# Hybrid streaming encoder on eight cores: the order of attention's products and of the weight splits around it

## The chip, the cores and the metric

One Trainium2 chip, all 8 cores, one program on each. A core has five engines: TensorE (PE) multiplies matrices, VectorE (DVE), ScalarE (ACT) and GpSimd (POOL) work elementwise, and SyncE (SP) issues the loads. Each engine takes its own queue in order; semaphores tie the queues together. The time is the device time of the slowest core in microseconds, as the median of several runs.

## The reference

Two layers over 16 meta tokens and 1024 tokens of width 1024, in float32. Layer 0 mixes by a gated linear recurrence (HGRN2) with 8 heads of 128, layer 1 by sliding-window attention with 16 query heads on 4 key/value heads, sinks and a relative bias. Every mixer and every feed-forward network (SwiGLU, width 2816) is followed by a normalisation of the residual:

```python
for layer in range(DEPTH):
    if layer < N_A:
        mix = hgrn2_mixer(h, w_in_a[layer], lb_all[layer], gnorm_a[layer], w_out_a[layer])
    else:
        mix = swa_sink_mixer(h, w_q_b[j], k_sh, v_sh, sinks_b[j], w_out_b[j], bias_meta, bias_band, band_mask)
    h = layer_norm(ALPHA * h + mix, ln_gain[layer, 0], ln_bias[layer, 0])
    h = layer_norm(ALPHA * h + swiglu(h, w_ffn_in[layer], w_ffn_out[layer]),
                   ln_gain[layer, 1], ln_bias[layer, 1])
    if layer == N_A - 1:
        k_flat, v_flat = jnp.split(h @ w_kv, 2, axis=-1)
return h[:, N_META:]
```

Attention in layer 1 takes queries from `h @ w_q`, logits `q k + bias`, a softmax with one more logit in the denominator (the sink), the product with the values, and `@ w_out`.

## The kernel before

**Rows and cores.** Each core owns 128 tokens (tile 0, the own rows) and also computes 80 side rows (tile 1: the 64 tokens ahead of its own, and the 16 meta tokens), which its attention needs as keys and values. No core waits for another. All weights are streamed from HBM by every core, in 192 units of 128 x 1024 float32 (512 KB); with 28 tiles of history tokens and the two row tiles the stream has 222 units.

**Precision by splits.** A product is made in three matmuls in a rounded format: each operand is split into a high and a low half. For every unit ScalarE writes the high half (`split_hi`, L537, the activation at L553), then VectorE subtracts it from the raw tile (`split_lo`, L555, L562), or GpSimd does for the units that `lo_on_gpsimd` (L275) names (`split_pool`, L572). TensorE waits for the low half (`wait_split`). A split of a 128 x 1024 unit takes ScalarE about 1.05 us, VectorE 1.2 and GpSimd 2.4.

**The stream.** SP issues the loads in the order of the units (`stream`, L501). The raw tiles form a ring (`RAW_STAGES`, L245) that grows at four points: 5 buffers, 6 from the feed-forward network of layer 0, 8 from unit ("ob", 0, 1) of attention (the two buffers that held the side rows' residual and input, free once the side rows are normalised, `n_lo[1] >= 4`), and more behind. SP waits for the low half of the buffer's former unit, and then issues. As SP takes them in order, one late buffer holds up every load behind it. Unit 142, ("qb", 1, 2), and unit 148, ("ob", 0, 0), share raw5; 143 and 149, ("ob", 1, 0), share raw0.

**Order of the splits.** `product_blocks` (L144) writes the order of the products, from which the order of the units and the place of each split weight follow. `split_points` (L292) lists named points with the greatest number of units that are split there, and a unit is split at the first point at which its place is free and the number allows. Each engine's program calls `split_hi`, `split_lo` or `split_pool` at those points between its other work, so a point is a place in three queues. The numbers are written by hand.

**The mixer** runs over 2 groups of 4 heads. A group ends with 9 blocks ("i", g, t), in each of which TensorE makes a product of 24 matmuls, a decay product (L793) that waits for VectorE's LGL (L1163), the products of one level, and a state product.

**Behind the mixer** (`out_a_*`, L1337 and L1347): for the own rows (t = 0) and then the side rows (t = 1), VectorE makes the group norm (`out_vector`, L1097), TensorE transposes, ScalarE and VectorE split the result into YH and YL (L861, L1134), which the output product waits for. The residual's norm comes next.

**Attention** (`attn_tensor` and the rest from L1818): query product 0 (24 matmuls on bank 0), query product 1 without its last unit, values of the own rows, keys of heads 0 and 1, scores of head batches 0 and 1, keys of the other heads, the last query unit, values of the side rows; then transposes of the probabilities, products with the values, and the output product, batch by batch. Inside the second query product, `between` puts the transposes of the first four query tiles (`q_turn(0)`, behind its first unit, needs ScalarE's evacuation `queries()`), and those of the normalised side rows (behind its third unit). On ScalarE the order is: splits, `queries()`, splits, `queries_turned(0)`, the norm of the side rows, evacuations of values and keys, and the exponentials.

**The last network** (`ffn_*`, layer 1) runs 11 steps of an "in" product (24 matmuls) and an "out" product (12 matmuls), each with its hidden rows' split. It ends in the last norm, whose gains and biases GpSimd loads (`rows(3)`).

Of the kernel before, what the change touches and what calls it, by code (L numbers as in the profile page):

```python
# [25 lines left out]
P = 128  # L26
# [9 lines left out]
HIST = 7  # L36
# [107 lines left out]
def product_blocks():  # L144
# [35 lines left out]
    for name in [("values", 0), ("keys", 0), ("keys", 1)]:  # L180
        panel(name, [("kv", k) for k in range(4)])
    panel(("qb", 1, 1), [("qb", 1, 3)])
    panel(("values", 1), [("kv", k) for k in range(4)])
# [61 lines left out]
RAW_STAGES = [(0, RAW), (UNIT_NO[WEIGHTS[N_MIXER]], RAW_EXTRA), (UNIT_NO[("ob", 0, 1)], RAW_SIDE),  # L245
# [25 lines left out]
POOL_ATTENTION = [1, 1, 0, 0, 1, 1, 1, 1, 1, 1, 1, 1]  # L271
# [20 lines left out]
def split_points():  # L292
# [25 lines left out]
    def ffn(layer, after_turn, after_in):  # L318
        for s, (j, t) in enumerate(STEPS[layer]):
            if layer == 1 and s > 1:  # L320
                points.append((("turn", layer, j, t), DONE[("in", layer, j, t)] - 2, 2 if s == 2 else after_turn))
            if layer == 1 and s > 0:
                after(("in", layer, j, t), 2 if s == 2 else after_in)
# [21 lines left out]
    ffn(1, 3, 3)  # L345
    return points
# [17 lines left out]
def trunk(nc, A, out):  # L364
    ctx = ExitStack()
    with ctx:
# [730 lines left out]
        def out_vector(dve, g, tiles=(0, 1)):  # L1097

            for t in tiles:
# [9 lines left out]
                if g > 0:  # L1109
# [4 lines left out]
                    .then_inc(o_chain, 1)  # L1114
                dve.wait_ge(o_chain, e + 3)
# [430 lines left out]
        def ffn_tensor(pe, layer, norm):  # L1546
# [13 lines left out]
            def out(s, between=None, wide=None):  # L1560
# [13 lines left out]
                for w in units:  # L1574
# [60 lines left out]
        def ffn_scalar(act, layer, norm):  # L1635
# [41 lines left out]
            else:  # L1677
# [13 lines left out]
                for s, (j, t) in enumerate(steps[3:], 3):  # L1691
# [3 lines left out]
                    split_hi(act, ("in", layer, j, t))  # L1695
                hidden(len(steps) - 1)
            if layer == 0:
# [4 lines left out]
                split_hi(act, ("rows1", 0))  # L1702
                norm_scalar(act, 1, 0, ACC[0])

        def ffn_vector(dve, layer, norm):
# [49 lines left out]
            else:  # L1755
# [21 lines left out]
                for s, (j, t) in enumerate(steps[3:], 3):  # L1777
# [3 lines left out]
                    split_lo(dve, ("in", layer, j, t))  # L1781
                hidden(len(steps) - 1)
            if layer == 0:
# [8 lines left out]
                norm_split_vector(dve, 1, 0, ACC[0], lambda: split_lo(dve, ("rows1", 1)))  # L1792
                split_lo(dve, ("out", 0, FG - 1, 1))
# [18 lines left out]
        OT = [3, 2]  # L1812

# [4 lines left out]
        def attn_tensor(pe):  # L1818
# [25 lines left out]
            def values_of(t):  # L1844

                n = ROWS[t]
                to = bank[2][0:n, 2 * P * t:2 * P * (t + 1)]
# [56 lines left out]
            def out_b(b, hf):  # L1904
                if b == 0:
# [26 lines left out]
            turn(1)  # L1932
# [19 lines left out]
        def attn_scalar(act):  # L1952
# [13 lines left out]
            def values_of(t):  # L1966
                n = ROWS[t]
                act.wait_ge(gemm, DONE[("values", t)])
                nc.scalar.activation(VV[t][0:n, :], bank[2][0:n, 2 * P * t:2 * P * (t + 1)], ACT.Copy).then_inc(a_vev, 1)
# [25 lines left out]
            split_hi(act, ("rows1", 1))  # L1995
# [5 lines left out]
            split_hi(act, ("queries", 2))  # L2001
# [5 lines left out]
            norm_scalar(act, 1, 1, ACC[1])  # L2007
# [326 lines left out]
```

## Time and profile before

| | us |
|---|---|
| three runs | 682.09, 682.39, 682.46 |
| the profiled execution | 679.32 |
| its span on the slowest core, core 3 | 677.7 |
| spans of the other cores | 667.7 to 676.6 |
| TensorE busy on core 3 | 663.0 (98%) |
| VectorE, ScalarE, GpSimd busy | 463.3, 358.9, 121.5 |
| bytes read from HBM | 124.5 MB |

The span runs from the first to the last instruction of a core. The profiled execution's own time is 1.6 us longer than its longest span. A busy share of 98% says that TensorE's queue is nearly always full; what is left is the few stretches in which it waits, and how fast its clock runs. The granted clock is a share of full speed.

### The profile page before, as it was taken

Reading aid. Unit: us, or ns where it says so; the run is one execution under the profiler, and the core shown is the slowest. Engines: PE = TensorE matmul, PEld = TensorE weight load, DVE = VectorE, ACT = ScalarE, POOL = GpSimd, SP = SyncE. Lnnn points to the kernel's source line nnn. Section 1 sums busy time; section 2 is a strip of 40 time slices with the busy share of each in tenths; the row PEclk is TensorE's granted clock in tenths of the full one; section 3 lists DMA queues with packets and bytes.
Section 4 is the critical chain, followed back from the end, with each engine's and each line's share of the span. In section 5 each row is a group of like instructions: output and inputs, shape, how many; then the busy total and the mean of one; then the engine's idle time right before and its main releaser. Section 6 shows DMA issues by size and latency. Waiting matters only on the chain.

```text
span 677.7 us, 10974 instructions; the slowest of 8 cores (667.7 to 677.7 us)
## 1 busy us (share of the span) xinstructions
PE 663.0 (98%) x3464; PEld 552.8 (82%) x3464; DVE 463.3 (68%) x635; ACT 358.9 (53%) x522; POOL 121.5 (18%) x91
## 2 busy tenths in 40 slices
PE   8999999999999999999999999999999999999995
PEld 6898878888988888887777988899978778888884
DVE  4643577772933658767974777777676769887785
ACT  4742475545441666646523555554345685576661
POOL 0205520000452500003404000000008540000000
PEclk9999999999999999999999999999999999888887
DMA  8972499934631512248656997787723969999960
GB/s 239 263 200 93 142 176 104 205 98 125 197 115 52 178 50 63 94 156 267 211 194 189 271 290 223 226 254 211 215 90 106 285 232 230 346 332 319 344 228 32
DMA packets 35735, 129.54 MB, mean 191 GB/s; under 512 B 4080, under 2 KB 4288, under 8 KB 35680
## 3 DMA queue, kind: packets, MB, share of 16 engines
q1 hardware_dynamic: 32256, 116.73, 55.3%
q0 software_dynamic: 3008, 11.62, 9.3%
q10 hardware_dynamic: 416, 0.50, 0.3%
q8 instruction: 30, 0.49, 0.3%
q14 instruction: 25, 0.20, 0.1%
HBM read 124.50 MB, written 4.33 MB: 190 GB/s over the span
## 4 chain that ended last, share of the span: by engine, by line
PE 89%; DVE 4%; DMA 3%; issue 2%; ACT 1%; POOL 0%; DVEq 0%; SPq 0%; ACTq 0%; POOLq 0%
PE bank L591 15%; PE bank L593 15%; PE bank L592 15%; PE bank L1478 9%; PE bank L1581 5%; PE bank L1582 5%; PE bank L1583 5%; PE bank L1479 4%; PE bank L728 4%; PE bank L729 2%; PE bank L671 2%; PE bank L824 2%; DMA raw<-in_weights 1%; DMA side_raw<-in_weights 1%; DVE WL L562 1%
## 5 line engine op out<-in xcount | busy, mean ns | idle before, releaser
L562 DVE TENSOR_TENSOR WL<-raw,WH 128x1024 fp32r<-128x1024 f32 x134 | 163.9, 1272 | 47.9 <-ACT WH L553 47.8
L553 ACT ACTIVATE WH<-raw 128x1024 fp32r<-128x1024 f32 x146 | 145.8, 1050 | 16.8 <-DMA raw<-in_weights 14.0
L591 PE MATMUL bank<-WH,XRH 128*128 128x512 f32 x224 | 90.0, 402 | 0.0
L592 PE MATMUL bank<-WL,XRH 128*128 128x512 f32 x224 | 88.8, 396 | 0.0
L593 PE MATMUL bank<-WH,XRL 128*128 128x512 f32 x224 | 88.7, 396 | 0.0
L1478 PE MATMUL bank<-XB,WH 128*128 128x416 f32 x288 | 87.3, 368 | 0.0
L591 PE MATMUL bank<-WH,XB 128*128 128x512 f32 (+1 forms) x200 | 83.8, 419 | 1.2 <-DVE WL L562 0.9
L593 PE MATMUL bank<-WH,XB 128*128 128x512 f32 (+1 forms) x200 | 81.8, 409 | 0.0
L592 PE MATMUL bank<-WL,XB 128*128 128x512 f32 (+1 forms) x200 | 81.7, 409 | 0.0
L562 DVE TENSOR_TENSOR XRL<-raw,XRH 128x1024 fp32r<-128x1024 f32 x28 | 39.3, 1408 | 60.8 <-ACT XRH L553 60.8
L1479 PE MATMUL bank<-XB,WL 128*128 128x208 f32 x288 | 74.3, 258 | 0.0
L1479 PEld LDWEIGHTS bank<-XB,WL 128*128 128x128 f32 x288 | 55.0, 191 | 0.4
L1478 PEld LDWEIGHTS bank<-XB,WH 128*128 128x128 f32 x288 | 54.1, 188 | 1.2
L1581 PE MATMUL bank<-WH,HWH 128*128 128x512 f32 (+1 forms) x132 | 54.4, 412 | 0.0
L1582 PE MATMUL bank<-WL,HWH 128*128 128x512 f32 (+1 forms) x132 | 53.8, 407 | 0.0
L1583 PE MATMUL bank<-WH,HWL 128*128 128x512 f32 (+1 forms) x132 | 53.7, 407 | 0.0
L1419 POOL TENSOR_TENSOR stat<-stat,minus_half 128x1 f32<-128x1 f32 (+1 forms) x6 | 6.0, 994 | 261.1 <-DVE stat L1394 261.1
L593 PEld LDWEIGHTS bank<-WH,XRL 128*128 128x128 f32 x224 | 42.2, 188 | 10.2
L592 PEld LDWEIGHTS bank<-WL,XRH 128*128 128x128 f32 x224 | 42.2, 189 | 9.5
L591 PEld LDWEIGHTS bank<-WH,XRH 128*128 128x128 f32 x224 | 42.2, 189 | 9.4
L591 PEld LDWEIGHTS bank<-WH,XB 128*128 128x128 f32 (+1 forms) x200 | 38.1, 190 | 12.6 <-issue 3.3
L593 PEld LDWEIGHTS bank<-WH,XB 128*128 128x128 f32 (+1 forms) x200 | 38.0, 190 | 10.7
(239 smaller groups left out, 1218.2 us busy)
## 6 DMA issues: line engine op xcount, KB each, us to landing
raw<-in_weights SPq DMA_DIRECT2D x146, 512.0 KB, 6.4
raw<-in_hist SPq DMA_DIRECT2D x28, 512.0 KB, 5.5
raw_late<-in_weights SPq DMA_DIRECT2D x18, 512.0 KB, 17.8
bias_raw<-in_weights SPq DMA_DIRECT2D x12, 512.0 KB, 19.1
bias_scratch<-AO POOLq DMA_DIRECT2D x1, 3712.0 KB, 41.3
out_raw<-in_weights SPq DMA_DIRECT2D x6, 512.0 KB, 18.3
R<-in_weights SPq DMA_DIRECT2D x5, 512.0 KB, 18.9
side_raw<-in_weights SPq DMA_DIRECT2D x5, 512.0 KB, 19.1
```

The costliest lines, as they stand in the source:

```text
L553: nc.scalar.activation(hi, raw_of(u), ACT.Copy).then_inc(hi_done, 1)
L562: nc.vector.tensor_tensor(lo, raw_of(u), hi.bitcast(F32), ALU.subtract)\
L591: nc.tensor.matmul(to, sh, wh, start=one, stop=False)
L592: nc.tensor.matmul(to, sh, wl, start=False, stop=False)
L593: m = nc.tensor.matmul(to, sl, wh, start=False, stop=end)
L671: m = nc.tensor.matmul(bank[2][:, cols], FH[:, c, cols], VH[k % 2][:, cols], start=k == 0 and a == 0, stop=k == HIST - 1 and a == GROUP - ...
L728: nc.tensor.matmul(to[:, 0:2 * BOTH], WH[at][:, cols], XB[:, k, :], start=k == 0, stop=False)
L1478: nc.tensor.matmul(bank[m][:, 0:2 * BOTH], WH[at][:, cols], XB[:, k, :], start=k == 0, stop=False)
L1479: return nc.tensor.matmul(bank[m][:, 0:BOTH], WL[at][:, cols], XB[:, k, 0:BOTH], start=False, stop=k == KT - 1)
L1581: nc.tensor.matmul(to, sh, wh, start=j == 0 and k == 0, stop=False)
L1582: nc.tensor.matmul(to, sh, wl, start=False, stop=False)
L1583: m = nc.tensor.matmul(to, sl, wh, start=False, stop=j == FG - 1 and k == 1)
```

## The change

It reorders; the arithmetic and the number of instructions stay. In the mixer, the third of the units that were split in block 7 of each group is split in block 8. Behind the mixer, the own rows' YL is made inside the side rows' group norm, and one unit's split moves from point ("oa", 1, 0, 0) to ("oa", 1, 1, 0). In attention the products come as: keys 0, last query unit, scores 0 and 1, values 0, keys 1, transposes, values 1; the side rows' transposes stand behind the first unit of the second query product; values 1 use bank 6; split points around it have new numbers and places. The two side buffers join the ring at unit ("ob", 1, 2). Unit ("ob", 0, 1) is split low by VectorE. In the last step of the last network the two last units are split and waited for one by one. The last norm's gains and biases are loaded once 220 high halves are made.

```diff
@@ product_blocks @@
-    for name in [("values", 0), ("keys", 0), ("keys", 1)]:
+    panel(("keys", 0), [("kv", k) for k in range(4)])
+    panel(("qb", 1, 1), [("qb", 1, 3)])
+    for name in [("values", 0), ("keys", 1), ("values", 1)]:
         panel(name, [("kv", k) for k in range(4)])
-    panel(("qb", 1, 1), [("qb", 1, 3)])
-    panel(("values", 1), [("kv", k) for k in range(4)])
@@ the ring @@
-(UNIT_NO[("ob", 0, 1)], RAW_SIDE),
+(UNIT_NO[("ob", 1, 2)], RAW_SIDE),
-POOL_ATTENTION = [1, 1, 0, 0, 1, 1, 1, 1, 1, 1, 1, 1]
+POOL_ATTENTION = [1, 1, 0, 0, 1, 1, 0, 1, 1, 1, 1, 1]
@@ split_points @@
                 after((part, g, t), 2 if (part, g, t) == ("i", NG - 1, I_TILES[-1]) or part == "f" and t == F_HIST[-1]
-                      else None)
+                      or part == "i" and t == I_TILES[HIST - 1] else None)
-    after(("oa", 1, 0, 0), 3)
-    after(("oa", 1, 1, 0), 2)
+    after(("oa", 1, 0, 0), 2)
+    after(("oa", 1, 1, 0), 3)
-    for n in range(2):
-        points.append((("rows1", n), DONE[("out", 0, FG - 1, 1)], 1))
-    after(("out", 0, FG - 1, 1), 1)
+    for n, most in enumerate([1, 3]):
+        points.append((("rows1", n), DONE[("out", 0, FG - 1, 1)], most))
+    after(("out", 0, FG - 1, 1), 2)
     for n in range(3):
-        points.append((("queries", n), DONE[("qb", 0)], [1, 5, 0][n]))
-    after(("qb", 1, 0), 2)
+        points.append((("queries", n), DONE[("qb", 1, 0)], [3, 1, 0][n]))
+    after(("keys", 0), 2)
     for b in range(BATCHES):
-        points.append((("batch", b), DONE[("values", 1)], [2, 1, 2, 1][b]))
+        points.append((("batch", b), DONE[("values", 1)], [3, 0, 1, 1][b]))
@@ out_vector @@
+                if between and t == 1:
+                    between()
@@ out_a_vector @@
-            out_vector(dve, NG - 1)
-            out_split_vector(dve, NG - 1, [0])
+            out_vector(dve, NG - 1, lambda: out_split_vector(dve, NG - 1, [0]))
@@ ffn_tensor, out @@
+                late = layer == 1 and j == FG - 1
+                for w in units[:1] if late else units:
                     wait_split(pe, UNIT_NO[w])
                 for i, (k, f) in enumerate(order):
+                    if late and i == 1:
+                        wait_split(pe, UNIT_NO[units[1]])
@@ ffn_scalar, end of layer 0 @@
                 split_hi(act, ("rows1", 0))
+                split_hi(act, ("rows1", 1))
                 norm_scalar(act, 1, 0, ACC[0])
@@ ffn_vector, end of layer 0 @@
                 split_lo(dve, ("rows1", 0))
-                norm_split_vector(dve, 1, 0, ACC[0], lambda: split_lo(dve, ("rows1", 1)))
-                split_lo(dve, ("out", 0, FG - 1, 1))
+                norm_split_half(dve, 1, 0, ACC[0], 0)
+                norm_split_half(dve, 1, 0, ACC[0], 1)
@@ attn_tensor @@
             product(pe, ("qb", 1, 0), XH[0][:, 0:6], XL[0][:, 0:6], P, bank[1][:, :], True, False,
-                    between={1: lambda: q_turn(0), 3: lambda: norm_tensor(pe, 1, 1, ACC[1])})
-            values_of(0)
+                    between={1: lambda: (q_turn(0), norm_tensor(pe, 1, 1, ACC[1]))})
             pe.wait_ge(n_lo[1], 4)
             keys(0)
+            product(pe, ("qb", 1, 1), XH[0][:, 6:], XL[0][:, 6:], P, bank[1][:, :], False, True)
             scores(0)
             scores(1)
+            values_of(0)
             keys(1)
-            product(pe, ("qb", 1, 1), XH[0][:, 6:], XL[0][:, 6:], P, bank[1][:, :], False, True)
-            values_of(1)
             turn(0)
             pe.wait_ge(a_kev, 2)
             q_turn(1)
+            values_of(1)
@@ attn_scalar @@
-            split_hi(act, ("rows1", 1))
             split_hi(act, ("out", 0, FG - 1, 1))
             split_hi(act, ("queries", 0))
             queries()
             nc.scalar.activation(alpha_ident[:, :], ident, ACT.Copy, scale=ALPHA).then_inc(a_al, 1)
             split_hi(act, ("queries", 1))
-            split_hi(act, ("queries", 2))
+            norm_scalar(act, 1, 1, ACC[1])
             queries_turned(0)
@@ attn_vector @@
             norm_stats(dve, 1, 1)
-            split_lo(dve, ("queries", 0))
+            split_lo(dve, ("rows1", 1))
             norm_rows(dve, 1, 1)
+            split_lo(dve, ("out", 0, FG - 1, 1))
+            norm_split_vector(dve, 1, 1, ACC[1])
             split_lo(dve, ("queries", 1))
             split_lo(dve, ("queries", 2))
-            norm_split_vector(dve, 1, 1, ACC[1])
@@ later_gpsimd @@
-            def rows_second():
+            def rows_last():
                 rows_used(2)
+                pool.wait_ge(hi_done, len(UNITS) - 2)
                 rows(3)
```

By these points ScalarE splits units 142 to 144 ahead of the own rows' norm (before: 142 and 143 behind it), then 145 and 146, then 147, 148 and 149 ahead of `queries()` (before: 144 ahead of it, 145 to 149 behind it), then 150.

## Rows read from the trace of the kernel before

**Rows 1.** View of all cores: span and mean granted clock of the slowest core

```profile
core 3: 677.7 us, clock 0.968
```

**Rows 2.** Windows, core 3: length, busy of five engines, clock, DMA, GB/s

```profile
500.00:555.00 55.00, 53.20 (x332) 41.50 (x331) 37.39 (x66) 34.31 (x76) 30.85 (x15) 1.00 0.65 200
571.00:640.00 69.00, 69.00 (x271) 57.25 (x270) 56.58 (x59) 43.92 (x55) 0.00 (x0) 0.81 0.99 327
```

**Rows 3.** Waits of TensorE on core 3: total us, times, longest

```profile
PE bank L591 <- DVE YL L1134: 1.2, 1, 1.2
PE bank L1869 <- ACT KA L1964: 0.8, 1, 0.8
```

**Rows 4.** Timeline, core 3, last blocks of group 0: start, us, engine, line

```profile
144.34 0.40 PE L592 MATMUL bank<-WL,XRH 128*128 128x512 f32 x1
144.58 0.39 PE L593 MATMUL bank<-WH,XRL 128*128 128x512 f32 x1
145.43 0.47 PE L793 MATMUL bank<-LGH,later_r 128*128 128x512 f32 x1 [0.46 <-DVE LGL L1163]
153.37 1.03 PE L837 MATMUL bank<-QS,KP 128*80 128x128 f32 x8
...
150.32 0.43 DVE L1077 TENSOR_TENSOR PM<-PM,MP 128x256 f32<-128x256 f32 x1 [0.17 <-DVE MP L1064]
```

**Rows 5.** Timeline of core 3 behind the mixer

```profile
319.06 0.60 ACT L861 ACTIVATE YH<-bank 128x512 fp32r<-128x512 f32 x1 [0.44 <-PE bank L705]
...
320.57 0.68 DVE L1134 TENSOR_TENSOR YL<-bank,YH 128x512 fp32r<-128x512 f32 x1
327.71 0.69 DVE L1374 SCALAR_TENSOR_TENSOR R<-R,bank 128x512 f32<-128x512 f32 x1
...
331.97 0.63 PE L1427 MATMUL bank<-const,R 128*128 128x128 f32 x4 [0.20 <-DVE R L1411]
```

**Rows 6.** Timeline of core 3 ahead of attention: VectorE, SP's queue, TensorE

```profile
507.89 1.23 DVE L562 TENSOR_TENSOR WL<-raw,WH 128x1024 fp32r<-128x1024 f32 x1 [2.36 <-ACT WH L553]
509.64 0.67 DVE L1374 SCALAR_TENSOR_TENSOR R<-R,bank 80x512 f32<-80x512 f32 x1
513.01 1.95 DVE L1405 SCALAR_TENSOR_TENSOR R<-R,stat,gainB 80x512 f32<-80x512 f32 x2
...
509.19 0.33 SPq L527 DMA_DIRECT2D raw<-in_weights  x1
...
514.23 0.60 PE L1824 MATMUL bank<-const,QK 128*128 128x128 f32 x4
536.99 0.65 PE L1899 MATMUL bank<-PT,VV 128*64 128x256 f32 x4
```

**Rows 7.** Loads issued at 509.19, 511.46, 470.00, 521.29: KB, us to landing

```profile
raw<-in_weights SPq DMA_DIRECT2D x1, 512.0 KB, 3.9
...
raw<-in_weights SPq DMA_DIRECT2D x1, 512.0 KB, 4.4
...
raw<-in_weights SPq DMA_DIRECT2D x1, 512.0 KB, 4.7
...
side_raw<-in_weights SPq DMA_DIRECT2D x1, 512.0 KB, 7.1
```

**Rows 8.** Core 0: a window behind its own rows' wait, and that wait

```profile
323.30:326.70 3.40, 3.40 (x10) 2.58 (x9) 3.40 (x2) 1.77 (x3) 2.16 (x1) 0.50 0.39 112
...
PE bank L591 <- DVE YL L1134: 2.0, 1, 2.0
```

**Rows 9.** Timeline of core 3 at the end: last output products and VectorE

```profile
666.37 0.43 PE L1582 MATMUL bank<-WL,HWH 128*128 128x512 f32 x1
666.63 0.43 PE L1583 MATMUL bank<-WH,HWL 128*128 128x512 f32 x1
666.91 0.52 PE L1581 MATMUL bank<-WH,HWH 128*128 128x512 f32 x1
...
666.13 0.42 DVE L1712 TENSOR_TENSOR HWL<-bank,HWH 128x256 fp32r<-128x256 f32 x1 [1.35 <-ACT HWH L1644]
```

More of the change, by code:

```diff
@@ L240 @@
 FREE_AT.update({u: LAST_USE[BEFORE[u]] if u in BEFORE else 0 for u in UNITS if u[0] == "x"})
-RAW_STAGES = [(0, RAW), (UNIT_NO[WEIGHTS[N_MIXER]], RAW_EXTRA), (UNIT_NO[("ob", 0, 1)], RAW_SIDE),
+RAW_STAGES = [(0, RAW), (UNIT_NO[WEIGHTS[N_MIXER]], RAW_EXTRA), (UNIT_NO[("ob", 1, 2)], RAW_SIDE),
               (UNIT_NO[("in", 1, 1, 0)], RAW_BIAS), (UNIT_NO[("in", 1, 2, 0)], RAW_OUT + 2 * FFN_ONLY)]
@@ L320, in ffn @@
             if layer == 1 and s > 1:
-                points.append((("turn", layer, j, t), DONE[("in", layer, j, t)] - 2, 2 if s == 2 else after_turn))
-            if layer == 1 and s > 0:
+                points.append((("turn", layer, j, t), DONE[("in", layer, j, t)] - 2,
+                               2 if s == 2 else 1 if j == FG - 1 else after_turn))
+            if layer == 1 and 0 < s < len(STEPS[1]) - 1:
                 after(("in", layer, j, t), 2 if s == 2 else after_in)
@@ L345, in split_points @@
     ffn(1, 3, 3)
+    points.append((("last", 0), DONE[("in", 1, FG - 1, 0)], 1))
     return points
@@ L1095, in cross_vector, with out_vector @@
                                     ALU.mult).then_inc(x_op, 1)
-        def out_vector(dve, g, tiles=(0, 1)):
-            for t in tiles:
+        def out_vector(dve, g, between=None):
+            for t in range(2):
                 n, e = ROWS[t], 3 * (g * 2 + t)
@@ L1573, in out @@
                     order = [(k, f) for f in range(2) for k in range(2)]
-                for w in units:
+                late = layer == 1 and j == FG - 1
+                for w in units[:1] if late else units:
                     wait_split(pe, UNIT_NO[w])
                 for i, (k, f) in enumerate(order):
+                    if late and i == 1:
+                        wait_split(pe, UNIT_NO[units[1]])
                     at = PLACE[units[k]]
@@ L1690, in ffn_scalar @@
                 split_hi(act, ("in", 1, 2, 0))
-                for s, (j, t) in enumerate(steps[3:], 3):
+                for s, (j, t) in enumerate(steps[3:-1], 3):
                     hidden(s - 1)
@@ L1695, in ffn_scalar @@
                     split_hi(act, ("in", layer, j, t))
+                hidden(len(steps) - 2)
+                split_hi(act, ("turn", layer, FG - 1, 0))
+                silu(len(steps) - 1)
+                split_hi(act, ("last", 0))
                 hidden(len(steps) - 1)
@@ L1776, in ffn_vector @@
                 split_lo(dve, ("in", 1, 2, 0))
-                for s, (j, t) in enumerate(steps[3:], 3):
+                for s, (j, t) in enumerate(steps[3:-1], 3):
                     hidden(s - 1)
@@ L1781, in ffn_vector @@
                     split_lo(dve, ("in", layer, j, t))
+                hidden(len(steps) - 2)
+                product_of(len(steps) - 1)
+                split_lo(dve, ("turn", layer, FG - 1, 0))
                 hidden(len(steps) - 1)
+                split_lo(dve, ("last", 0))
             if layer == 0:
@@ L1812, in trunk @@
         OT = [3, 2]
+        VT = [2, 6]
         def by_kv(tile, par):
@@ L1846, in values_of @@
                 n = ROWS[t]
-                to = bank[2][0:n, 2 * P * t:2 * P * (t + 1)]
+                if t == 1:
+                    pe.wait_ge(a_lg, 1)
+                to = bank[VT[t]][0:n, 0:2 * P]
                 for i, (w, _) in enumerate(dict(BLOCKS)[("values", t)]):
@@ L1968, in values_of @@
                 act.wait_ge(gemm, DONE[("values", t)])
-                nc.scalar.activation(VV[t][0:n, :], bank[2][0:n, 2 * P * t:2 * P * (t + 1)], ACT.Copy).then_inc(a_vev, 1)
+                nc.scalar.activation(VV[t][0:n, :], bank[VT[t]][0:n, 0:2 * P], ACT.Copy).then_inc(a_vev, 1)
             def exps(b):
@@ L2006, in attn_scalar @@
             m.then_inc(a_snk, 1)
-            norm_scalar(act, 1, 1, ACC[1])
-            values_of(0)
+            split_hi(act, ("queries", 2))
             keys(0)
-            split_hi(act, ("qb", 1, 0))
+            split_hi(act, ("keys", 0))
             exps(0)
@@ L2015, in attn_scalar @@
             queries_turned(1)
+            values_of(0)
             values_of(1)
@@ L2188, in later_gpsimd @@
             ffn_splits(0)
-            split_pool(pool, ("out", 0, FG - 1, 1))
-            split_pool(pool, ("queries", 0))
+            split_pool(pool, ("rows1", 1))
             norm_gpsimd(pool, 1, 1)
             rows_ready(pool, 1, 1)
-            split_pool(pool, ("queries", 1))
+            split_pool(pool, ("queries", 0))
             rows(2)
             rows_used(1)
-            split_pool(pool, ("queries", 2))
-            split_pool(pool, ("qb", 1, 0))
+            split_pool(pool, ("keys", 0))
             split_pool(pool, ("batch", 0))
@@ L2205, in later_gpsimd @@
             split_pool(pool, ("ob", 1, 2))
-            rows_second()
+            rows_last()
             norm_gpsimd(pool, 3, 0)
```

5 lines of the change are left out of this document (2 added, 3 removed).

## The prediction

> **What bounds the kernel now.** First the view of all cores: the run's time is that of its slowest core, core 3 with a span of 677.7 us, at a mean granted clock of 0.968 [rows 1]. The stage windows say where the difference arises: from 571 us on core 3 is granted 0.81, and in that stretch TensorE is busy all of the time (69.00 of 69.00 us) [rows 2]. So on the slowest core it is TensorE in every stage, and the weight stream is not what ends last. What a change is worth is what it takes from or adds to TensorE's idle time on core 3. The list of TensorE's waits is short: 1.2 us for the own rows' low half behind the mixer (YL) and 0.8 for the keys' evacuation in attention [rows 3]; in all TensorE is idle for 1.8 us between 500 and 555, 53.20 of 55.00 busy [rows 2], the rest of it ahead of the transposes of the softmax. The timeline adds two stalls in front of the decay product of the last block but one of each group [rows 4].
>
> **Split moved on in each group.** Matmuls start 0.24 us apart (144.34 to 144.58), the next at 145.43 instead of 144.81, so 0.61 us is lost and the next start is 0.08 late as well, on the queue's restart [rows 4]. VectorE is behind: in that block it makes three splits, each of 1.2 us as the one in [rows 6]. One of them goes to the next block. Everything behind it on VectorE comes 1.2 us earlier, more than 0.69. What is late next? In the next block VectorE ended at 150.75 and TensorE wanted its result at 153.37, or 0.69 sooner now; 1.2 us fits. The buffer raw3 is refilled some 6 us later on SP's queue, and its new unit is used 20 us after that. Two groups: -1.4 us (bounds -1.4 and 0).
>
> **Own rows.** ScalarE's high half ends at 319.66, but VectorE's low half starts only at 320.57, behind the side rows' norm; it moves ahead of that, to 319.77, 0.8 us sooner [rows 5]. That isn't the gain: 10 us on, TensorE already waits 0.20 us for the norm's rows (331.97), and these hang on VectorE, which still has four splits to make. VectorE itself gains the 0.20 us in which it waited for GpSimd, and 0.22 us that it waited for TensorE ahead of the multiply-add at 327.71. So TensorE's stall moves from one place to the other, and -0.4 us is left (bounds 0 and -0.8). The split moved from one point to the next there is on an engine with room: 0.
>
> **Attention, the cover.** With keys, then the last query unit, ahead of the scores, the scores' wait for the evacuated keys has 6 matmuls of 0.23 us over it; with values 0 and keys 1 behind the scores, softmax has those 48 matmuls over it; turn 1 has values 1 between. All three waits go: 1.8 us [rows 2], and with a late restart behind each (0.08 to 0.2 us) 2.3 us.
>
> **Attention, what it costs.** Here I follow one weight, ("ob",0,0), number 148. Its raw buffer (raw5) is freed when VectorE has made the low half of number 142. Before, that was at 507.89 to 509.12, and SP issued the load at 509.19 [rows 6]. In the new order 142's low half stands behind norm_stats of the side rows. These took 3.37 us (from 509.64 to the split's next neighbour at 513.01); they now start when the own rows' second low half is through, 507.55, and end 510.92. The split ends 512.14, the load is issued at 512.2. The load took 3.9 us [rows 7], so it lands at 516.1. Before, nobody minded: its high half was behind the queries' evacuation on ScalarE. Now ScalarE has numbers 147, 148 and 149 ("queries", 0) ahead of the evacuation, and its queue is in order. 148's high half runs 516.3 to 517.3. Then 149, issued 0.45 us behind 148: by its own row 4.4 us, hence 517.0; by the row of a load issued close behind another in a full queue 7.1, hence 519.8; I take the row between, 4.7 for one issued 1.14 us behind its neighbour, which with 0.45 instead is 5.4, hence 518.1 [rows 7]. 149's high half runs 518.2 to 519.3, evacuation 519.2 to 519.8 (0.60 us, as the tile of the same form in [rows 5]), TensorE's query transposes 519.95. TensorE reaches them at 514.23 as before [rows 6], so it stands still for 5.7 us (bounds 4.5 and 7.4). It could not do other work: the wait is in its own queue, and queued behind it are the side rows' transposes, the other two query units, keys and scores. Those rows are made on VectorE long before its end, so the stall covers their wait.
>
> The Trainium skill (DMA: Bandwidth & Descriptors, on the cost of one DMA) has about 2.0 us fixed plus bytes over 436 GB/s, 3.2 us for 512 KB as an estimate; the row has 3.9, and the row is used. By the page's figure the stall would be 0.7 us shorter.
>
> From there to the first product with the values (attend 0) the work is that of before in another order, so the shift is the stall less the cover, 5.7 - 2.3 = +3.4 us (bounds +2.2 and +5.1): attend 0 at 540.4 in place of 536.99 [rows 6].
>
> **The clock.** Core 0 shows what a long stall does: it waited 2.0 us for YL, and from 323.30 to 326.70 its granted clock was 0.50, the level of 1.2 GHz, with matmuls of 0.43 us in place of 0.23 [rows 8]. 3.4 us at that rate lose 1.6 us. Core 3's shorter waits in attention, none over 0.8, left it at 1.00 [rows 2, 3]. A stall of 5.7 us is nearly three times the one that brought the clock down, so I add +1.6 us (bounds 0, if the fall lies wholly inside the stall, and +3.2, twice core 0's). The Trainium skill agrees (TensorE: Matmul & The Clock Gate, Part 1: an idle TensorE is taken to 1.2 GHz, and a busy one comes back to 2.4).
>
> **The edits that cost nothing.** Side buffers later in the ring: the loads no longer wait for the side rows, they come earlier, and nobody waited for them. ("ob",0,1)'s low half to VectorE, which in "queries", 1 waits anyway: 0. One more split ahead of attended(1) on ScalarE, 0.95 us: the exponentials behind it had 0.68 us of idle, and TensorE has the first output product in between: 0 (at worst +0.3). Final gains and biases loaded behind 220 high halves, about 657 us, and wanted at 672: 0 for core 3. **The tail:** with the splits of the last unit apart, the last one starts on VectorE behind the hidden rows' low half (666.13, holding 0.33), runs to 667.7, and TensorE, which began at 666.91, wants it from its fourth matmul, 667.7: +0.1 us (0 to +0.3) [rows 9]. Cores at 1.00 gain about a microsecond there, but they aren't the last.
>
> **Sum.** -1.4 - 0.4 + 3.4 + 1.6 = +3.2 us by 571 us. If the clock falls to 0.81 at the same moment, that work is done at 0.263 us a matmul in place of 0.233 (0.26 by 666.37 to 666.63 [rows 9]), so 3.2 becomes 3.6; the tail makes 3.7. The profiled execution took 679.32 us (span 677.7 and 1.6 around it), the three runs have a median of 682.39, 3.1 above it. I put the difference on the median: 682.39 + 3.7 = 686.1 us.
>
> **Rivals.**
> *The stall stays, the clock doesn't fall.* For it: core 0's fall began behind its wait, at 323.3; here it may come and go while TensorE stands still, and then nothing is lost. Against: core 0's outlasted the wait by 4 us. -1.8 + 3.4 = 1.6, times 1.13, and 0.1: 684.3 us.
> *Other side: the buffer chain doesn't bind.* One mechanism: 148 and 149 are in their buffers when ScalarE comes to them. For it: the load's landing is a DMA's, and those before 148 were never late; loads lie idle for microseconds in front of most splits. Against: the issue is tied to 142's low half, and 509.12 to 509.19 shows the tie [rows 6]. Then only cover and the two mixer edits are left: -1.4 - 0.4 - 2.3 = -4.1, times 1.13, and 0.1: 677.9 us. It decides where the stall is under 4.1 us with the clock up, that is where the queries are evacuated before 518.2.
> *Near that point:* 149 lands by 4.4 us after issue and the clock stays: stall 4.6, -1.8 - 2.3 + 4.6 = +0.5, times 1.13, and 0.1: 683.1, no change that can be told.
> *Contended loads.* The 7.1 us of [rows 7] for 149, stall 7.4, and clock low for twice as long: -1.8 + 5.1 + 3.2 = 6.5, times 1.13: 689.8 us.
>
> **Numbers.** Forecast 0.60, clock stays 0.14, chain doesn't bind 0.14, near the point 0.07, contended 0.05. About 0.2%, 1.4 us, is what can be told from no change here. Slower by more: 0.60 + 0.05 + 0.12 = 0.77; within: 0.07 and 0.02 of the second case, 0.09; faster 0.14. The likeliest case's own range is 683.9 to 688.5. To leave out no more than the other side and a sliver above: 681.2 to 689.6.
>
> **What the profile after would show.** Right: a wait of TensorE for QK (released by ScalarE) of 4.5 to 7.4 us near 513 us; ScalarE idle until a load of raw lands ahead of it; granted clock 0.50 for some microseconds behind; no wait for LGL near 144 and 292 us; YL's wait down to about 0.3 us but that for the norm's rows up to about 0.9; no wait for KA, none before the turns. Wrong: a QK wait under 4 us, or the slowest core at another place than core 2 or 3, where the tail and the stream would count.

## The result, and the profile after it

The changed kernel takes 688.25 us (median of 6 runs, 685.10 to 704.37); the kernel before, run beside it, takes 682.42. The ratio is 1.007, 95% interval 1.0054 to 1.0085, that is 3.7 to 5.8 us slower. The forecast was +3.7 (686.1 us), the lower end of that. Here and in the table of the experiments the medians are of all runs, while the ratios with an interval leave out runs in which one of the chip's two dies ran longer at a lower clock; on the chip of after_again, pool_later, evac_pool and old_tail every run was of that kind.

All cores of the profiled execution of the changed kernel (687.94 us), span and mean granted clock, which answers to [rows 1]:

```profile
core 0: 683.2 us, clock 0.965
core 1: 686.3 us, clock 0.962
...
core 3: 683.2 us, clock 0.964
core 4: 674.0 us, clock 0.989
core 5: 669.2 us, clock 0.996
core 6: 685.2 us, clock 0.961
...
```

A mean of 0.96 to 0.97 belongs to a core that is at 0.81 for the last 100 us. In the profile before these were cores 2 and 3, here they are three pairs, in other executions other pairs, and on one chip none. The time is that of the slowest core at that level. So I compare cores of one level, and the accounts below go by core 3, which has it in both profiles.

TensorE's waits on core 1 (us in total, times, longest), against [rows 3]:

```profile
PE bank L1840 <- ACT QK L1974: 6.9, 1, 6.9
PE bank L593 <- DVE WL L564: 2.2, 2, 1.6
...
PE bank L1901 <- DVE PR L2090: 1.4, 1, 1.4
PE bank L1430 <- DVE R L1414: 0.5, 1, 0.5
PE bank L593 <- DVE YL L1138: 0.4, 1, 0.4
```

The first line is the forecast stall ahead of q_turn(0); it is 5.6 us on core 3, and 4.1 to 6.9 us over the eight cores. On each core it is as long, to 0.1 us, as the load of 149 takes from issue to landing, so it is this load that makes the cores differ. The waits for KA and for LGL are gone; YL's is 0.4 and the norm's rows (L1430) took over 0.5. The line of L1901 I had not forecast: TensorE waits 1.4 us for the products of over_total(2), on every core. The second line lies at the start of the kernel, where core 3 waits 1.6 us (0.9 before); so does a wait of 1.8 us for SQ that both kernels have and that the prediction's list of waits leaves out.

The timeline of core 3 around the stall (start, us, engine, line, in brackets the idle time before it and who ended it), which answers to [rows 6]:

```profile
508.00 1.04 ACT L555 ACTIVATE WH<-raw 128x1024 fp32r<-128x1024 f32 x1
509.37 1.22 DVE L564 TENSOR_TENSOR WL<-raw,WH 128x1024 fp32r<-128x1024 f32 x1
510.67 5.25 SPq L529 DMA_DIRECT2D raw<-in_weights  x5
515.57 1.06 ACT L555 ACTIVATE WH<-raw 128x1024 fp32r<-128x1024 f32 x1 [6.54 <-DMA raw<-in_weights]
516.83 1.06 ACT L555 ACTIVATE WH<-raw 128x1024 fp32r<-128x1024 f32 x1 [0.20 <-DMA raw<-in_weights]
517.80 0.58 ACT L1974 ACTIVATE QK<-bank 128x512 f32<-128x512 f32 x1
518.52 1.09 PE L1840 MATMUL bank<-const,QK 128*128 128x128 f32 x4 [5.61 <-ACT QK L1974]
540.64 0.65 PE L1918 MATMUL bank<-PT,VV 128*64 128x256 f32 x4
```

This is the chain of the prediction, link by link: the low half of 142 ends at 510.59, SP's queue moves 0.08 us later, ScalarE stands idle for 6.54 us with 147 done, splits 148 and 149 as they land, evacuates the queries, and TensorE goes on. The last row is attend 0.

Windows of core 3 (length, five busy times, clock, DMA share, GB/s), the first from the clock's own record of the fall:

```profile
515.54:522.36 6.82, 3.84 (x17) 3.48 (x18) 1.54 (x3) 5.49 (x12) 6.82 (x4) 0.50 0.73 265
522.36:530.00 7.64, 7.64 (x56) 6.52 (x54) 2.39 (x4) 2.24 (x3) 2.56 (x4) 1.00 0.90 263
571.00:576.50 5.50, 5.50 (x26) 4.47 (x25) 5.16 (x6) 4.63 (x6) 0.00 (x0) 1.00 0.97 266
576.60:580.00 3.40, 3.40 (x15) 2.80 (x15) 3.40 (x5) 2.47 (x5) 0.00 (x0) 0.81 0.98 282
```

The granted clock went to 0.50, the level of 1.2 GHz, while TensorE stood still, and stayed there for 3.8 us of work. The fall to 0.81 comes at 576.6, not at 571 as in [rows 2]: it moved along with the work.

And the place of the second stall, core 3:

```profile
547.99 2.38 POOL L574 TENSOR_TENSOR WL<-raw,WH 128x1024 fp32r<-128x1024 f32 x1
548.17 3.02 DVE L2090 TENSOR_SCALAR PR<-PR,sm 128x208 f32<-128x208 f32 x4
550.63 0.30 PE L1901 MATMUL bank<-const,PR 128*128 128x128 f32 x1 [1.36 <-DVE PR L2090]
```

Four products that need 1.04 us (in pool_later below) take 3.02. The first takes 2.31 us and ends 0.1 us behind GpSimd's subtract (550.37); the other three take 0.32 each, one started every 0.24 us, and the last ends 0.8 us behind the subtract. It is so on all eight cores.

Where core 3's +5.5 us of span (677.7 to 683.2) came from, by these marks of TensorE, of the kernel before

```profile
507.10 0.39 PE L591 MATMUL bank<-WH,XB 128*128 128x512 f32 x1
557.97 0.81 PE L748 MATMUL bank<-const 128*128 128x256 f32 x3
669.89 0.43 PE L1583 MATMUL bank<-WH,HWL 128*128 128x512 f32 x1
```

and of the changed one

```profile
505.82 0.39 PE L593 MATMUL bank<-WH,XB 128*128 128x512 f32 x1
563.36 0.59 PE L750 MATMUL bank<-const 128*128 128x256 f32 x2
675.40 0.43 PE L1589 MATMUL bank<-WH,HWL 128*128 128x512 f32 x1
```

(first product of the queries; end of attention; last product), with the transposes and attend 0 from above and [rows 6]:

| stretch | before | after | difference |
|---|---|---|---|
| start to first product of the queries | 507.10 | 505.82 | -1.3 |
| to the query transposes | 7.13 | 12.70 | +5.6, the stall |
| to attend 0 | 22.76 | 22.12 | -0.6: cover and slow clock |
| to the end of attention | 20.98 | 22.72 | +1.7, mostly the second stall |
| to the last product | 111.92 | 112.04 | +0.1 |

The first row is less than the 1.8 us of the forecast because core 3's waits at the start of the kernel are 0.7 us longer here.

### The profile page after: what moved, and what is told of

The parts are those of the page before. It is cut to its first block, busy times and chain, and to the rows that moved or that the text cites. A ratio compares the mean times of both kernels' runs of the same rounds, so it can differ in the third digit from the quotient of the medians.

```text
span 686.3 us, 10976 instructions; the slowest of 8 cores (669.2 to 686.3 us)
## 1 busy us (share of the span) xinstructions
PE 665.4 (97%) x3464; PEld 555.1 (81%) x3464; DVE 463.7 (68%) x636; ACT 358.8 (52%) x522; POOL 120.3 (18%) x90
## 4 chain that ended last, share of the span: by engine, by line
PE 90%; DVE 4%; DMA 3%; issue 2%; ACT 1%; DVEq 0%; SPq 0%; POOL 0%; ACTq 0%; POOLq 0%
PE bank L593 16%; PE bank L594 15%; PE bank L595 15%; PE bank L1481 9%; PE bank L1587 5%; PE bank L1588 5%; PE bank L1589 5%; PE bank L1482 4%; PE bank L730 4%; DMA raw<-in_weights 3%; PE bank L673 2%; PE bank L826 2%; PE bank L731 2%; PE bank L830 1%; DVE WL L564 1%
## 5 line engine op out<-in xcount | busy, mean ns | idle before, releaser
L555 ACT ACTIVATE WH<-raw 128x1024 fp32r<-128x1024 f32 x147 | 147.5, 1050 | 33.6 <-DMA raw<-in_weights 26.5
L594 PEld LDWEIGHTS bank<-WL,XB 128*128 128x128 f32 (+1 forms) x200 | 38.5, 192 | 9.6
```

The lines of the kernel that those rows point to most:

```text
L555: nc.scalar.activation(hi, raw_of(u), ACT.Copy).then_inc(hi_done, 1)
L594: nc.tensor.matmul(to, sh, wl, start=False, stop=False)
```

## The experiments

They ran on several chips; every kernel is compared with the kernel before on its own chip. "Span" is the mean over all cores and runs of a kernel that were at 1.00 to the end, and of those with 0.81 only in the last 100 us. For the changed kernel these are 671.7 and 683.3. It ran on another chip than the first four, but in the one profiled execution of the kernel before that belongs to it the means are 670.1 and 677.2, and the kernel before has 670.1 and 677.9 on the chip of the first four, so I compare across the two.

| kernel | us (runs) | before | ratio | span at 1.00 / with 0.81 |
|---|---|---|---|---|
| evac_first | 680.50 (14) | 680.52 | 0.9947 (0.9883 to 1.0011) | 665.5 / 677.3 |
| lo142_early | 679.27 (12) | 680.52 | 0.9949 (0.9897 to 1.0001) | 665.2 / 676.4 |
| warm_fill | 683.25 (12) | 680.52 | 0.9987 (0.9938 to 1.0036) | 669.6 / 680.9 |
| mixer_rows | 678.00 (12) | 680.52 | 0.9966 (0.9935 to 0.9997) | 668.0 / 675.9 |
| after_again | 697.41 (11) | 691.36 | 1.0088, of medians | |
| pool_later | 695.59 (8) | 691.36 | 1.0061, of medians | |
| evac_pool | 690.14 (8) | 691.36 | 0.9982, of medians | |
| old_tail | 689.07 (8) | 691.36 | 0.9967, of medians | |
| mixer_rows2 | 673.16 (6) | 675.44 | 0.9970 (0.9951 to 0.9988) | 668.5 / - |
| evac_pool2 | 667.91 (4) | 675.44 | 0.9888 (0.9873 to 0.9903) | 663.5 / - |
| loads_sooner | 665.73 (4) | 675.44 | 0.9859 (0.9843 to 0.9875) | 662.7 / - |
| side_sooner | 671.07 (12) | 674.67 | 0.9949 (0.9925 to 0.9973) | 665.8 / - |

**The stall: ScalarE's order.** evac_first moves three splits behind the evacuation:

```
-    points.append((("queries", n), DONE[("qb", 1, 0)], [3, 1, 0][n]))
+    points.append((("queries", n), DONE[("qb", 1, 0)], [1, 3, 0][n]))
             queries()
-            split_hi(act, ("queries", 1))
             norm_scalar(act, 1, 1, ACC[1])
             queries_turned(0)
             ...                     # sink columns
+            split_hi(act, ("queries", 1))
...
             split_pool(pool, ("queries", 0))
+            split_pool(pool, ("queries", 1))
```

> The changed kernel with the high halves of units 148 to 150 put behind the queries' evacuation, the side rows' high halves and the sink columns on ScalarE; all loads, buffers and low halves as they are. Theory (the evacuation stands behind two splits that wait for late loads): TensorE's wait for QK of 4.3 to 7.1 us goes, the granted clock stays at 1.00 between 512 and 530 us, what is left ahead of the keys is a wait of 0.3 to 1 us for the side rows' low halves; the slowest core gains 5 us of stall and 1.6 to 3 of clock, at 0.81 behind 577 us some 13 per cent more: 680 to 682 us, 6 to 8 under the changed kernel, 0 to 2 under the kernel before. Rival (the loss lies in the new order of attention and its second stall, or in the 0.81 clock): at most 3 us gained, 685 to 687.

TensorE's waits on its core 3:

```profile
PE bank L1901 <- DVE PR L2090: 2.7, 2, 1.4
...
PE bank L1430 <- DVE R L1414: 0.5, 1, 0.5
```

No wait for QK is left, no core falls to 0.50, and cores at either level end 6 us sooner than in the changed kernel: the lower end of what the theory gave; the rival's 3 us is out. The loads of 148 and 149 were issued at 511.04 and 511.46 and landed at 515.77 and 517.03, as late as before; nobody waited for them now. What is missing stands in the first line: the same product wait now comes twice, ahead of turn(0) too, where GpSimd's low halves run under over_total(0):

```profile
524.88 4.74 POOL L574 TENSOR_TENSOR WL<-raw,WH 128x1024 fp32r<-128x1024 f32 x2
526.90 3.56 DVE L2090 TENSOR_SCALAR PR<-PR,sm 128x208 f32<-128x208 f32 x4
```

Here the first product starts 0.4 us before the first of two subtracts in a row is through (527.30), and it ends only behind the second one (529.75 against 529.62). Seven of the eight cores show this. The expected wait for the side rows' low halves did not come.

**The stall: the buffer tie.** lo142_early puts one low half back:

```
-                norm_split_half(dve, 1, 0, ACC[0], 0)
-                norm_split_half(dve, 1, 0, ACC[0], 1)
+                norm_split_vector(dve, 1, 0, ACC[0], lambda: split_lo(dve, ("rows1", 1)))
             norm_stats(dve, 1, 1)
-            split_lo(dve, ("rows1", 1))
```

> The changed kernel with the low half of unit 142 back between the two low halves of the own rows, ahead of norm_stats of the side rows; nothing else. Theory (the buffer raw5 ties the load of 148 to that low half): loads 148 and 149 are issued near 506.5 instead of 510.7 and 511.1, land near 511.5 and 512.5, the queries are evacuated near 514.5 and TensorE waits 1.5 to 2.5 us instead of 5.8 on core 3; the clock falls not or for one record: 682 to 684 us. Rival (the loads are late by the queue and not by the buffer): their landing moves by less than 2 us and the wait stays above 4 us, 686 to 688.

On core 2 the loads of 148 and 149 were issued at 507.15 and 507.57 and landed at 511.45 and 513.52:

```profile
511.58 1.06 ACT L555 ACTIVATE WH<-raw 128x1024 fp32r<-128x1024 f32 x1 [1.60 <-DMA raw<-in_weights]
513.65 1.06 ACT L555 ACTIVATE WH<-raw 128x1024 fp32r<-128x1024 f32 x1 [1.01 <-DMA raw<-in_weights]
514.62 0.58 ACT L1973 ACTIVATE QK<-bank 128x512 f32<-128x512 f32 x1
515.34 0.63 PE L1839 MATMUL bank<-const,QK 128*128 128x128 f32 x4 [1.49 <-ACT QK L1973]
```

The issue comes 3.5 us sooner than on core 3 of the changed kernel, 4.5 us if counted from the first product of the queries, and TensorE's wait for QK is down to 1.0 to 1.8 us on five cores and nothing on three. Those three wait 0.7 to 1.0 us for the products ahead of turn(0) instead. So both links hold, the tie of the buffer and the place in ScalarE's queue; loosening the second takes the stall away, loosening the first takes most of it. The time, 679.27, lies 3 us under the least that the theory gave: 1.9 of it is this chip (680.52 for the kernel before, 682.42 on the first), and for the rest the theory had put the gain too low; the spans are 6.5 and 6.9 us shorter than the changed kernel's.

**The clock by itself.** warm_fill keeps TensorE busy through the wait:

```
-                    between={1: lambda: (q_turn(0), norm_tensor(pe, 1, 1, ACC[1]))})
+                    between={1: lambda: (keep_clock(ident, const[:, 0:WARM_W], bank[2], 11), q_turn(0),
+                                         norm_tensor(pe, 1, 1, ACC[1]))})
```

> The changed kernel with 11 more matmuls of TensorE (0.38 us each, 4.2 us, their result is never read) ahead of the query transposes, so that TensorE works through most of its wait for QK; no core's wait is shorter than these. Theory (the fall of the clock to 0.50 behind the wait costs 1.6 to 3.2 us of its own): the wait shrinks to 0.1 to 2.9 us, no record at 0.50 near 516 us, and the attention behind it runs at 0.233 us a matmul: 1.5 to 3.5 us faster than the changed kernel, 684.5 to 686.5. Rival (the slow clock lies inside the wait): the time stays within 0.5 us of the changed kernel's 688.

Its core 3 in two windows; the wait for QK that is left there is 2.1 us:

```profile
512.00:520.00 8.00, 5.90 (x28) 4.84 (x28) 3.52 (x4) 2.98 (x5) 6.55 (x2) 1.00 0.94 290
520.00:530.00 10.00, 10.00 (x75) 8.71 (x74) 3.98 (x6) 4.62 (x11) 5.52 (x5) 1.00 0.74 204
```

The transposes come no sooner (519.76), but the clock stays at 1.00 and attend 0 follows them after 20.3 us instead of 22.1: 1.8 us. The spans are 2.1 and 2.4 us shorter than in the changed kernel. The theory holds.

**The mixer's two edits alone** (mixer_rows, and mixer_rows2 on another chip; the diff is that of the change for these lines).

> The kernel before with two edits alone: the weight split of each group moved one block on, and the own rows' low half ahead of the side rows' norm (with the one split moved there). By the prediction's terms -1.4 and -0.4 us, at 0.81 behind 571 us up to 13 per cent more: 680.4 us, 1.8 to 2.0 under the kernel before. Rival (the gain is given back at the head of the stream or in a later wait): within 0.7 us of the kernel before.

2.1 and 2.0 us by the spans at both levels, ratio 0.9966 and then 0.9970. The terms hold.

**The second stall.** On a chip where clocks fell more often, first the changed kernel again:

> The changed kernel itself once more, beside the three others of this set. By its first result 1.007 times the kernel before; waits for QK of 4 to 7 us, a fall to 0.50 behind them and the wait of 1.4 us ahead of turn(2) on every core. If its ratio here is under 1.004, the first result was a matter of that chip.

Its 1.0088 is not under 1.004: the loss isn't one chip's. The waits for QK are there (4.1 to 5.4 us). The wait ahead of turn(2) is 1.4 us on cores 4 to 7; on cores 0 to 3, which were granted 0.81 for about 15 us of attention, it is 0 to 1.0, against the expectation. pool_later makes GpSimd wait:

```
-            split_pool(pool, ("batch", 0))
+            split_pool(pool, ("batch", 0), {("ob", 1, 3): lambda: pool.wait_ge(a_pn, 12)})
```

> The changed kernel with one wait more on GpSimd: its low half of unit 155 starts only when VectorE has made the four products of over_total(2). Nothing waits for 155 before the last output products. Theory (a subtract of GpSimd and these products of VectorE, both from SBUF to SBUF, can't run at once, and VectorE's first one stands still until GpSimd's is through): the four products take 1.1 to 1.4 us instead of 3.0, TensorE's wait of 1.4 us ahead of turn(2) goes, the time falls by 1.5 us. Rival (VectorE is late there because ScalarE's three splits ahead of the exponentials came late): the products stay at 3 us or the wait stays above 1 us, and the time within 0.4 us.

Core 5 of pool_later:

```profile
549.26 2.39 POOL L576 TENSOR_TENSOR WL<-side_raw,WH 128x1024 fp32r<-128x1024 f32 x1
551.80 1.04 DVE L2092 TENSOR_SCALAR PR<-PR,sm 128x208 f32<-128x208 f32 x4
553.05 2.39 POOL L576 TENSOR_TENSOR WL<-raw,WH 128x1024 fp32r<-128x1024 f32 x1 [1.40 <-DVE PR L2092]
```

The products take 1.04 us and TensorE's wait is gone on all eight cores. From attend 0 to the end of attention cores 4 to 7 take 21.1 us, where they take 22.7 in after_again; their mean span over all runs goes from 679.6 to 677.9 (without the run of 756.75), and the median of the kernel falls by 1.8 us. ScalarE's three splits are where they were, so the rival is out.

**All three waits away.** evac_pool adds to evac_first that wait and one of the same kind for 151 (behind over_total(1)); old_tail is evac_pool with the old end of the second feed-forward layer.

> The changed kernel with the high halves of 148 to 150 behind the queries' evacuation as in evac_first, GpSimd's low half of 155 behind over_total(2), and its low half of 151 behind over_total(1). Theory: none of the three waits (QK, turn(0), turn(2)) is left, no record at 0.50 in attention; against evac_first 2.8 us less (1.4 and 1.4), 677.3 us, or 0.995 of the kernel before; with that the cover that the prediction priced at 2.3 us comes out. Rival (the waits only move to the first output products, whose weights are now made later): at most 1 us less than evac_first.

> evac_pool with the splits of the last blocks of the second feed-forward layer and TensorE's wait for them as in the kernel before (the final rows' loads stay as changed). By the prediction the new tail costs the cores at 0.81 0.1 us (0 to 0.3) and gives those at 1.00 about 1 us: so this kernel is 0.1 us faster than evac_pool where a core is at 0.81, and cores at 1.00 have a span up to 1 us longer. Rival (the tail matters at 0.81 too): slower than evac_pool by over 0.5 us.

On five cores of evac_pool none of the three waits is left; cores 1 and 6 wait 0.8 and 1.0 us ahead of turn(0) and 0.6 for KA, core 2 waits 0.3 and 0.5. At 0.9982 of the kernel before it is 7.3 us under after_again, but not at the expected 0.995; cores 4 to 7, whose clock was higher, are 3.7 us under the kernel before (670.3 against 674.0, without the run of 737.20). Whether its cores lie the expected 2.8 us under evac_first's can't be read here, as the two ran on different chips; evac_pool2 below answers it. old_tail and evac_pool overlap (686.0 to 691.9, and 686.1 to 692.2 but for 717.07 and 737.20), so the tail is undecided at the level of 0.5 us. In the trace one thing is plain: old_tail has a wait on HB near the end on every core, here core 2, and evac_pool has none:

```profile
670.17 0.30 PE L1559 MATMUL bank<-const,HB 128*128 128x128 f32 x1 [0.39 <-DVE HB L1724]
```

**What the order of attention is worth.** On a third chip, where in the runs compared no core fell to 0.81, so that what is expected of cores at 0.81 stays untested:

> The kernel before with the two mixer edits alone, once more, as the partner of the next kernel on one chip: 1.8 to 2.0 us under the kernel before (0.997). In its trace TensorE's work from the first query transposes to attend(0) takes 22.6 to 22.8 us, with waits of 0.8, 0.4 and 0.65 us in it, as in the kernel before.

> All edits of the change, with the high halves of 148 to 150 behind the evacuation and two low halves of GpSimd behind VectorE's products. Against mixer_rows2 what differs is the order of attention and the tail. Theory (the cover term of the prediction, -2.3 us, is right, and the tail is worth nothing at 0.81): attend(0) comes 20.4 us behind the query transposes, and cores at 0.81 end 2.3 us sooner than in mixer_rows2, 4 to 4.5 us sooner than before. Rival (the keys' order gains nothing, since a wait goes over to the first output products): under 1 us sooner than mixer_rows2.

> The kernel of evac_pool with the low half of 142 between the own rows' low halves as in lo142_early, so that the loads from 148 on are issued some 4 us sooner. Theory (behind the evacuation these loads are no longer waited for): within 0.7 us of evac_pool2 on cores at 0.81; what waits of TensorE for a late low half there still are (0.8 to 3.3 us in all with the start) get shorter on some cores. Rival (the loads still bind): over 1 us faster.

TensorE's waits on core 2, mixer_rows2 first:

```profile
PE bank L1557 <- DVE HB L1721: 1.4, 1, 1.4
PE bank L1582 <- DVE HWL L1713: 0.8, 2, 0.5
...
PE bank L1870 <- ACT KA L1965: 0.7, 1, 0.7
PE bank L1883 <- DVE G L2080: 0.6, 1, 0.6
```

```profile
PE bank L595 <- DVE WL L564: 0.8, 2, 0.4
...
PE bank L1432 <- DVE R L1416: 0.5, 1, 0.5
```

The second fence is evac_pool2. From the query transposes to attend 0 it takes 20.4 us (511.83 to 532.22), mixer_rows2 22.1 (511.34 to 533.44; 22.1 to 22.8 over its cores, where 22.6 to 22.8 was expected), and the kernel before 22.76 on core 3 with its two later waits: the cover is worth 1.7 to 2.4 us. But the kernels differ by 5.2 us in the median and 5.0 in the mean span. The rest, some 3 us, is behind attention: TensorE waits 2.2 to 4.4 us in all on the cores of mixer_rows2 between 617 and 659 us, for hidden rows (HB and HWL above) that are made behind splits of late weights: on core 0 ScalarE stood idle for 2.0 us until a load had landed at 634.7, ahead of the high half of HWL's rows. On the cores of evac_pool2 TensorE waits 0.6 us at most. Where a core is at 0.81 the weights keep up, and these waits were not there before either (none on cores 2 and 3 of the kernel before), which is why evac_first gains 4.6 us on the kernel before at 1.00 and 0.6 with 0.81. Against the kernel before, evac_pool2's cores at 1.00 gain 7.2 us where evac_first's gained 4.6: the difference, 2.6, is by these spans what the two GpSimd waits are worth, against 2.8 expected. loads_sooner gains another 2.2 us in the median of four runs, 0.8 in the mean span: more than expected in the first, hardly so in the second. One core of evac_pool2's profile still waits 0.8 and 0.6 us in attention, none of loads_sooner's does, and that may be all of it, which is not shown.

The last run asked which edit took these waits for late weights away. In the changed kernel the side buffers join the ring at unit 153, not at 155 as the expectation has it; the edit puts them back to 150:

```
-... (UNIT_NO[("ob", 1, 2)], RAW_SIDE),
+... (UNIT_NO[("ob", 0, 1)], RAW_SIDE),
```

> The kernel of evac_pool with one edit: the buffers taken from the side rows join the ring at unit 150 again, as in the kernel before, and not at 155, so that the first loads into them wait for the side rows' low halves. Theory (this edit is what took TensorE's waits for late weights near 634 to 655 us off the cores at 1.00, since the loads stand in SP's queue in order): waits of 1 to 4 us in all are back there on most cores at 1.00, spans some 1 to 2 us longer than evac_pool2's 661.0 to 665.4 (ratio to before 0.991), nothing changed on cores at 0.81. Rival (those waits went through the other edits: order of attention, points of the splits, the tail): ratio 0.989 as evac_pool2, and no such waits.

My theory fell. The waits near 634 to 655 us did not come back on any core. Yet the cores gain 4.1 us on the kernel before where evac_pool2's gain 7.2, and this loss of 3 us is elsewhere; core 3:

```profile
516.91 0.33 SPq L529 DMA_DIRECT2D R<-in_weights  x1
523.25 1.06 ACT L555 ACTIVATE WH<-R 128x1024 fp32r<-128x1024 f32 x1 [5.47 <-DMA R<-in_weights]
524.22 0.33 ACT L1985 ACTIVATE KA<-bank 128x208 f32<-128x208 f32 x1
524.79 1.52 PE L1890 MATMUL bank<-KA,QA 64*128 64x208 f32 x8 [3.39 <-ACT KA L1985]
```

It is the first stall again in another place: 150's load waits for the side rows (issued at 516.91), its high half stands in ScalarE's queue ahead of the keys' evacuation, and TensorE waits 2.3 to 3.4 us for KA on five cores, four of which then show 0.50 for 3.4 us. So the later place of the side buffers is what keeps this order free of such a wait. Which of the other edits (the order of the blocks, the points) ended the late waits stays open.

## Why the prediction was right, and where not

- Split moved on, own rows: -1.8 forecast. No wait for LGL near 144 or 292 us; YL's wait is 0.4 instead of 1.2, that for the norm's rows 0.5 instead of 0.2 (0.9 forecast). mixer_rows measured -2.0. Right.
- Cover, -2.3: -2.4 on core 3 (20.4 in evac_pool2 and 20.3 in warm_fill, against 22.76), -1.7 on cores whose waits had been shorter. Right.
- Stall, 5.7 (4.5 to 7.4): 5.6 on core 3, 4.1 to 6.9 over all. The chain is right; its clock times were given without the 1.8 us already won, and in it 148 took 4.8 us and not 3.9, 149 5.6 (issued 511.09, landed 516.70) and not 5.4; on core 1, 149 took 6.9.
- Clock, +1.6 (0 to 3.2): 22.12 against 20.4 is +1.7 on core 3, +2.5 on core 1; warm_fill gave 1.8 back. Right.
- "One more split ahead of attended(1) on ScalarE ... 0 (at worst +0.3)": this step failed. It priced ScalarE's side alone. With the third split at that point three low halves of GpSimd run in a row (543.31 to 550.36 on core 3), and the last stands under over_total(2). Price: 1.6 us on every core (22.7 against 21.1 from attend 0 to the end of attention in pool_later). Two rows of the kernel before, core 3, could have told me:

```profile
541.97 2.41 POOL L572 TENSOR_TENSOR WL<-raw,WH 128x1024 fp32r<-128x1024 f32 x1
543.96 1.26 DVE L2072 TENSOR_SCALAR PR<-PR,sm 128x208 f32<-128x208 f32 x4
```

  The four products begin under a subtract that ends at 544.38, take 1.26 us in place of 1.04, and end 0.84 us behind it. There GpSimd had two in a row, and the second was nearly through.
- The factor 1.13 "if the clock falls at the same moment": it fell with the work, at 576.6. The term of 0.4 us was not there. In the profiles of the first two chips the fall comes 11 to 17 us behind the end of attention, and from there to the last product core 3 takes 112 us in both kernels.
- Tail, +0.1: the stretch behind attention is +0.1 by the table; old_tail could not tell the tail by itself. "Cores at 1.00 gain about a microsecond there": they gain more, 3 us or so behind attention, and not all by the tail.
- Side buffers, 0: no run has this edit alone. Taking it back out of evac_pool cost 3 us (side_sooner), so with the evacuation moved ahead it is not worth 0.
- The slowest core: I named core 2 or 3; it was core 1, which the prediction had put down as a sign of being wrong. It was not the tail or the stream that did it: other pairs of cores may fall to 0.81, and the longest stall among them then counts. The forecast was worked out for one core with a middling load, while the time goes by the slowest of eight.

So +3.7 less 0.4 and with 1.6 makes +4.9, near the middle of the measured interval. The large terms and their chain were right. That the forecast was off by 1 us and not by 1.6 is luck: two misses of opposite sign, of which the stall of the products is the larger.

## What to carry to other kernels

Ahead of an evacuation on an in-order queue, write down for each instruction in front of it which load it waits for and what frees that load's buffer; here one low half that came some 3 us later, with three splits moved ahead of the evacuation, stopped TensorE for 4 to 7. The loss was not in the new order of attention but in the splits hung beside it: with these put right the kernel is 1.1 to 1.4% faster than before on the one chip where no core fell to 0.81 (evac_pool2, loads_sooner, four runs each). And look at what runs on GpSimd under every SBUF-to-SBUF product of VectorE that is on the path.

## What the runs showed of the hardware that I had not expected

VectorE's products of SBUF by a scalar stand still under a GpSimd subtract on SBUF: the four take 1.04 us alone and 1.26, 3.02 or 3.56 with it, depending on when they begin, and each time the last of them ends 0.8 us behind GpSimd. With two subtracts in a row they stood behind both (evac_first). The Trainium skill (SBUF — State Buffer, section "Who interferes with whom") has it that such a VectorE operation in its two-port mode and a GpSimd one take a shared pair of ports in turn, each for a whole instruction, the one that came second standing still. The trace of the changed kernel agrees (2.31 us for the first product, 0.32 for each of the rest). In evac_first the first product starts ahead of the second subtract and stands behind it all the same, so the order of the starts in a trace does not tell who goes first.

The clock level of 0.81 goes by pairs of cores (0 and 1, 2 and 3, and so on), which pairs changes from execution to execution, and it costs a core 8 to 12 us here. The gain from shorter waits behind attention is seen at 1.00 alone (4.6 us against 0.6 in evac_first). And in the changed kernel a longer wait of TensorE went with a longer time at 0.50: 3.4 us on the three cores that waited 4.1 to 4.3 us, 6.8 on those with 5.0 to 5.7 and 10.2 on those with 6.0 and 6.9.
